# Order of work at the end of the last mLSTM head: first four output-projection weights split inside the head

**Profile.** The page is one execution under the profiler, slowest core; times in us unless marked ns, Lnnn a source line. Parts: engine busy times, 40 slices in busy tenths (PEclk is TensorE's granted clock), DMA queues, the critical chain, the costliest instruction groups (busy, mean ns, idle before and its releaser), DMA issues.

```text
span 2577.2 us, 44437 instructions
## 1 busy us (share of the span) xinstructions
PE 2455.7 (95%) x18877; PEld 2318.5 (90%) x18877; DVE 1374.4 (53%) x1814; ACT 772.9 (30%) x1049; POOL 357.5 (14%) x494
## 2 busy tenths in 40 slices
PE   7999999999889999999999999989988879999999
PEld 6999999999689999999999999788555479999998
DVE  4343334577565443334334438531888855766654
ACT  3222223443323222223222223224333322222222
POOL 1000000232001223000000000001211102444432
PEclk9999999999889999999999999999999899999999
DMA  3333334232114554322333323221444426888975
GB/s 107 90 90 90 103 90 138 75 93 68 45 45 146 163 162 113 99 83 83 95 91 99 93 81 90 66 59 46 148 147 147 148 73 198 283 300 295 301 241 167
DMA packets 444569, 325.18 MB, mean 126 GB/s; under 512 B 14713, under 2 KB 391845, under 8 KB 444301
## 3 DMA queue, kind: packets, MB, share of 16 engines
q1 hardware_dynamic: 427512, 274.90, 36.3%
q0 software_dynamic: 13232, 42.10, 4.5%
q10 hardware_dynamic: 3728, 6.87, 0.8%
HBM read 278.95 MB, written 44.99 MB: 126 GB/s over the span
## 4 chain that ended last, share of the span: by engine, by line
PE 85%; DVE 9%; ACT 2%; issue 2%; DMA 1%; POOL 0%; SPq 0%; DVEq 0%; ACTq 0%; POOLq 0%
PE ps L1918 71%; PE ps L2393 3%; PE ps L2184 2%; PE ps L2367 1%; PE ps L2223 1%; PE ps L2021 1%; DVE m_qcs L1683 1%; PE ps L2321 1%; DMA m_c_ring<-in_state_mlstm_C 1%; PE ps L2338 1%; DVE m_w_lo L1170 1%; PE ps L1982 0%; PE ps L2294 0%; ACT m_w_hi L699 0%; PE ps L2306 0%
## 5 line engine op out<-in xcount | busy, mean ns | idle before, releaser
L1918 PE MATMUL ps<-m_n_hi,m_w_hi 128*128 128x260 f32 x3808 | 774.5, 285 | 12.4 <-DVE m_w_lo L1170 11.5
L1918 PE MATMUL ps<-m_n_hi,m_w_lo 128*128 128x260 f32 x3808 | 770.9, 284 | 0.0
L1918 PE MATMUL ps<-m_n_lo,m_w_hi 128*128 128x260 f32 x3808 | 769.8, 284 | 0.0
L1918 PEld LDWEIGHTS ps<-m_n_hi,m_w_hi 128*128 128x128 f32 x3808 | 591.4, 190 | 16.0 <-DVE m_w_lo L1170 8.9
L1170 DVE TENSOR_TENSOR m_w_lo<-m_w_raw,m_w_hi 128x1024 fp32r<-128x1024 f32 (+1 forms) x312 | 409.0, 1311 | 365.9 <-ACT m_w_hi L699 361.2
L1918 PEld LDWEIGHTS ps<-m_n_hi,m_w_lo 128*128 128x128 f32 x3808 | 591.0, 190 | 0.0
L1918 PEld LDWEIGHTS ps<-m_n_lo,m_w_hi 128*128 128x128 f32 x3808 | 589.6, 190 | 0.0
L699 ACT ACTIVATE m_w_hi<-m_w_raw 128x1024 fp32r<-128x1024 f32 (+1 forms) x312 | 347.6, 1114 | 237.4 <-PE ps L1918 226.3
L1918 PE MATMUL ps<-m_h_hi,m_w_hi 128*128 128x260 f32 x1408 | 283.9, 283 | 0.0
L1918 PE MATMUL ps<-m_h_hi,m_w_lo 128*128 128x260 f32 x1408 | 283.1, 282 | 0.0
L1918 PE MATMUL ps<-m_h_lo,m_w_hi 128*128 128x260 f32 x1408 | 282.5, 282 | 0.0
(11 more groups left out here) (430 smaller groups left out, 2607.8 us busy)
## 6 DMA issues: line engine op xcount, KB each, us to landing
m_w_raw<-in_ffn_w_gate SPq DMA_DIRECT2D x88, 512.0 KB, 3.8
m_w_raw<-in_ffn_w_up SPq DMA_DIRECT2D x88, 512.0 KB, 3.8
m_w_raw<-in_ffn_w_down SPq DMA_DIRECT2D x64, 704.0 KB, 4.6
m_c_ring<-in_state_mlstm_C SPq DMA_DIRECT2D x128, 256.0 KB, 3.1
m_u_ring<-in_state_mlstm_C SPq DMA_DIRECT2D x128, 256.0 KB, 6.0
out_C_s<-m_u_ring POOLq DMA_DIRECT2D x128, 256.0 KB, 5.5
m_w_raw<-in_ev_w_in SPq DMA_DIRECT2D x32, 512.0 KB, 4.0
m_w_raw<-in_ml_w_in SPq DMA_DIRECT2D x32, 512.0 KB, 4.0
```

Of the source, the lines that this page charges most:

```text
L1918: last = mm(out[:, t, :], w[:, j % 2, c], r[:, k0 + k, t * HT:(t + 1) * HT], start=start and k == 0 and n == 0, stop=stop and k == kt - 1 ...
```

**Timings so far.**

- time, median of 3: 2576.56 us (2573.9 to 2580.11)
- the profiled execution: its time, its span: 2578.97 us, 2577.2 us
- TensorE busy: 2455.7 us (95%)
- VectorE busy: 1374.4 us (53%)
- ScalarE busy: 772.9 us (30%)
- GpSimd busy: 357.5 us (14%)
- chain that ended last, by engine: PE 85%, DVE 9%, ACT 2%, issue 2%, DMA 1%

**Task.**

```python
def odd_mixer(h, C0, n0, m0, conv0, w_in, conv_w, conv_b, wq, wk, wv, w_ig, b_ig, w_fg, b_fg, norm_g, skip, w_down):
    ...
    hc, C, n, m = mlstm_scan(rs(q), rs(k) * (M_DH ** -0.5), rs(v), ig, lf, C0.astype(f32), n0.astype(f32), m0.astype(f32))
    hc = head_norm(hc, norm_g, True).reshape(B, T, M_INNER) + skip.astype(f32) * xc.astype(f32)
    y = (hc * jax.nn.silu(z.astype(f32))).astype(h.dtype) @ w_down
    return y, C, n, m, conv_new
```

**Patch.** On ScalarE the first four `o_high` and the first two squares of the last head move ahead of the wait for the last head's `o_n`. On VectorE the first four `o_low` move between the last head's `divide`s and `samples`; the `y_full` and `y_low` of the last head move ahead of the sample chain's steps. On TensorE `square_sum` stands after one unit instead of three, `gather` after two instead of five, and `sample_columns` after five instead of eight. The instructions themselves stay as they are.

```diff
@@ -1101,33 +1101,32 @@
                 new_state(h, 3)
                 act.wait_ge(*reach("o_den", h + 1))
                 nc.scalar.activation(m_e, ps[:, 4, :], ACT.Abs).then_inc(S("o_ab"), 1)
+                if h == NH - 1:
+                    for i in range(OS):
+                        o_high(i)
+                    square_h(h, 0)
+                    square_h(h, 1)
                 act.wait_ge(*reach("o_n", h + 1))
                 nc.scalar.activation(npo[:, 4 * h:4 * h + 4], ps[:, 6, 0:4], ACT.Copy).then_inc(S("o_ne"), 1)
 
 
             p = NH - 1
-            square_h(p, 0)
-            square_h(p, 1)
-            o_high(0)
-            o_high(1)
             square_h(p, 2)
             square_h(p, 3)
-            o_high(2)
-            o_high(3)
+            o_high(4)
             root(p)
-            o_high(4)
-            sample_rows(p)
-            sample_square(p)
             o_high(5)
             y_high(KM - 4)
+            sample_rows(p)
+            y_high(KM - 3)
+            sample_square(p)
+            o_high(6)
             sample_root(p)
-            o_high(6)
-            y_high(KM - 3)
+            y_high(KM - 2)
+            y_high(KM - 1)
             o_high(7)
-            y_high(KM - 2)
             o_high(8)
             sample_high(p)
-            y_high(KM - 1)
             act.wait_ge(S("n_tr"), 1)
             nc.scalar.activation(npt[:, :], ps[0:NH * 4, 6, 0:P], ACT.Copy).then_inc(S("n_out"), 1)
             nc.scalar.activation(n_tok, ps[0:NS * NH, 7, :], ACT.Copy).then_inc(S("n_out"), 1)
@@ -1836,39 +1835,41 @@
                 link(v.reciprocal(m_e, m_e))
                 divide(h, 0)
                 divide(h, 1)
+                if h == NH - 1:
+                    o_low(0)
+                    o_low(1)
                 divide(h, 2)
                 samples(h, 4)
                 divide(h, 3)
+                if h == NH - 1:
+                    o_low(2)
+                    o_low(3)
                 samples(h, 5)
 
             p = NH - 1
-            o_low(0)
             samples(p, 6)
-            o_low(1)
             samples(p, 7)
-            o_low(2)
             variance(p)
-            o_low(3)
+            o_low(4)
             dve.wait_ge(*reach("o_sd", NH))
             link(v.reciprocal(rstd[:, 0:TP], rstd[:, 0:TP]))
-            o_low(4)
-            sample_center(p)
             y_full(KM - 4)
             o_low(5)
-            sample_variance(p)
             y_full(KM - 3)
             y_low(KM - 4)
-            o_low(6)
-            sample_scale(p)
+            sample_center(p)
             y_full(KM - 2)
             y_low(KM - 3)
+            sample_variance(p)
+            o_low(6)
+            y_full(KM - 1)
+            sample_scale(p)
+            y_low(KM - 2)
+            y_low(KM - 1)
             o_low(7)
             sample_y(p)
-            y_full(KM - 1)
-            y_low(KM - 2)
             o_low(8)
             sample_low(p)
-            y_low(KM - 1)
             dve.wait_ge(*reach("c_q", 2 * NH))
             acc_clear(X_STAGE["out_o"])
             for i, (d, q) in enumerate(OUT_O):
@@ -2396,16 +2397,15 @@
 
             p = NH - 1
             pe.wait_ge(*reach("o_yl", 4 * (NH - 1) + NH - 1))
-            for i in range(3):
-                out_unit(i)
+            out_unit(0)
             square_sum(p)
-            for i in range(3, 5):
-                out_unit(i)
+            out_unit(1)
             gather(p, 1)
-            for i in range(5, 8):
+            for i in range(2, 5):
                 out_unit(i)
             sample_columns(p)
-            out_unit(8)
+            for i in range(5, 9):
+                out_unit(i)
             pe.wait_ge(S("s_y"), NH)
             pe.wait_ge(*reach("o_v", NH))
             pe.wait_ge(*reach("o_ne", NH))
```

**After the run.** Change in run time: -0.19%.

| | before | after |
|---|---|---|
| time, median of 20 | 2576.61 us (2573.33 to 2581.25) | 2571.33 us (2568.57 to 2576.66) |
| ratio | | 0.9981, 95% interval 0.9975 to 0.9988 |
| span of the profiled execution | 2577.2 us | 2568.5 us |

A forecast was written before the change was run, and what follows sets the result against it. TensorE was taken to bound the stretch and what follows; 6.6 us of first gap plus some 6 us of later gaps, less 5 to 6 us of new waits, gave 7 us net, 2576.6 to 2569.6 (stated 2569.8), range 2565 to 2575.

The forecast's parts named there:

- TensorE is what binds there: From the last head's end through the nine units and transposes: a shift of the end reaches the kernel's end nearly whole.
- The first gap: TensorE idle 2048.8 to 2055.4 before unit 0: splitting four weights in ScalarE's idle time removes 6.6 us.
- The waits that take its place: TensorE idles about 5 us at `gather` for the last `samples`, then waits at `sample_columns` for VectorE until about 2081.5.
- The end of the nine units: Four units behind `sample_columns` take 11.6 plus 2.9 us, to 2096; about 7 us earlier than before.
- the sum: Over TensorE's stretch: 6.6 us first gap and some 6 us later gaps removed, about 5 to 6 us waits added; 7 us net.
- later waits removed: TensorE's gaps after the first one, in the nine units: some 6 us of them removed.
- new waits added: TensorE at `gather` and `sample_columns`: about 5 to 6 us of waiting added.
- slow beginnings behind the two new waits: Units 2 to 4 behind `gather` take about 11.4 us; four units behind `sample_columns` take 11.6 plus 2.9 us.
- The strongest way to slower: Waits before `gather` and `sample_columns` keep later units at low clock, 5.2 us each, not 2.9; 2582 us; slower had 0.05.

The follow-up runs named there:

- the kernel with the chains' order alone: Kernel before with only VectorE's and ScalarE's new order of norm and sample steps, four weights split late, TensorE's order as before: 2571.8 us, ratio 0.9981.

**Why the prediction was mostly right, and which step failed.**

**The time.** Forecast was a gain of 7 us, to 2569.8 us (2565 to 2575), with 0.62 on faster by over 0.2%; measured were 5.3 us less, 2571.33 us, ratio 0.9981 (0.9975 to 0.9988). (The working ends at 2569.6, the last line says 2569.8.) Direction and range held. The saving, 0.19%, lies just inside the bound of 0.2% that was thought likely to be passed, and the interval reaches over it on both sides. In the stretch that the change touches the saving is 6.1 us (54.8 to 48.7).

**TensorE is what binds there, and a shift reaches the end.** The path was said to run over TensorE, so that a shorter stretch shows in the time. Held: from the end of the transposes to the end of the span it is 473.6 us before and 474.9 after, so 1.3 us of the 6.1 were not kept in this pair of executions. In eight executions of eight kernels that part takes 473.1 to 476.0 us, so 1.3 us are within its scatter; what they are was not settled.

**The first gap goes.** The split of the first four weights was to fill idle time of ScalarE, so that TensorE starts unit 0 at once. Held as an event: the weights, asked for at 2032.0, are rounded from 2036.7 on while ScalarE had been idle, and unit 0 follows the head at once instead of 6.6 us later.

**The waits that take its place.** Held: forecast were about 5 us idle at the gather and a wait at `sample_columns` until 32.7 us into the stretch; measured were 6.2 us, and 33.3 us (2078.24 less 2044.92), with 7.0 us idle. The gather came at 14.7 us into the stretch, where the end of the last `samples` before stands for 14.0 (2062.80 less 2048.80); the last `samples` now also waits 1.6 us for its state blocks. The end of the nine units was set for 47.2 us into the stretch (2096 less 2048.8), and they ended at 48.1 (2093.05 less 2044.92), 0.9 us later: the columns began 0.6 us later, their own four matmuls took 1.1 us that had been left out, and the four units behind them took 13.7 us where 14.5 had been set. These 0.9 us are the difference between a saving of 7.0 us and the 6.1 us measured.

**The failed step: the sum, and where it puts the gain.** The sum booked 6.6 us of first gap as the largest saving, some 6 us of later waits removed, and 5 to 6 us of new waits added. The first term is not what the time was won with. Without the early split, and all else as changed, the 6.6 us gap is back and the stretch takes 49.0 us instead of 48.7; the early split alone gives 1.1 us in the stretch and none in the time (2576.0 us, ratio 1.0008, 0.9997 to 1.0018). A gap at the front is worth nothing while a later wait ends at the same time with or without it. Here that is the wait for the columns, which start at 33.3 us with the early split and at 33.7 without, because VectorE's own work sets them: it waits 1.8 us before them in the one kernel and not at all in the other. The other terms were mis-sized too. The later waits before, all removed, were 11.5 us and not 6. The new ones were 14.7 us and not 5 to 6; the prediction's own times, 5 us at the gather and 2075 to 2081.5 at the columns, make 11.5. And 2.7 us less busy time stand in no term. The errors cancel in part: 18.1 us removed less 14.7 added is 3.4 us of idle time, and with the 2.7 us that makes 6.1. So the total came near 7 partly by luck, while the forecast times of the gather, the columns and the end came near by the reading of VectorE's work.

**The main cause of the measured gain is the order of work on VectorE and ScalarE.** With this part alone, the split late and TensorE's order as before, the kernel takes 2571.8 us (ratio 0.9981, 0.9972 to 0.9990), and the stretch 48.8 us: 6.0 of the 6.1 us. The prediction gave this no term of its own. Before, VectorE came to `sample_center` at 2073.2 and stood for 4.9 us until the gather's row was there, with the `y_full` steps and the low part of unit 5's weights behind it in its program:

```profile
2072.47 0.69 DVE L1784 TENSOR_TENSOR m_o_lo<-m_o_raw,m_o_hi 128x512 fp32r<-128x512 f32 x1
2078.02 0.69 DVE L1736 TENSOR_REDUCE m_s<-m_h 128x1 f32<-128x512 f32 x1 [4.86 <-ACT m_h L1012]
```

In the whole change VectorE does a `y_full` there, and `sample_center` (L1735) follows without a wait:

```profile
2066.47 0.69 DVE L1783 TENSOR_TENSOR m_o_lo<-m_o_raw,m_o_hi 128x512 fp32r<-128x512 f32 x1
2067.07 0.75 DVE L1694 SCALAR_TENSOR_TENSOR m_tmp<-m_xm,m_vec,m_rstd 128x512 f32<-128x512 f32 x1
...
2069.86 0.68 DVE L1735 TENSOR_REDUCE m_s<-m_h 128x1 f32<-128x512 f32 x1
```

With the order of VectorE and ScalarE changed alone this wait is gone as well, and what TensorE gains by it comes in two parts, 3.8 us less idle and 2.2 us less busy. A wait of 4.9 us stays, but at unit 6 instead of unit 5; gone are the 1.0 us at unit 4, 2.8 of the 4.1 us at unit 8, and with these the third slow beginning of the clock (below). VectorE's and ScalarE's orders were not tried apart.

Moving just the first two `y_full`, their neighbours and unit 5's split ahead of that wait shortened the stretch by 3.7 us (to 51.1), though its time, 2575.7 us, could not be told from before. The other 2.3 us need the later moves too. The wait that differs most is unit 8's, 4.1 us without them and 1.3 us with them; that the last `y_full`, now ahead of the wait for the columns, is what shortens it was not tested by itself.

**Where the early split's gain went.** It is real, but TensorE's new order spends it. With the split and the chains' order, and TensorE's order as before, the stretch takes 44.8 us and the kernel 2568.4 us (ratio 0.9962, 0.9948 to 0.9976); the new order on TensorE gives 3.9 us of that back. Of its moves, the one of `sample_columns` from behind unit 7 to behind unit 4 is the costly one: TensorE stands for 7.0 us until VectorE's `sample_scale` is done, though unit 5's weights were ready before the wait began. With that one move undone the stretch takes 43.7 us and the kernel 2565.5 us (ratio 0.9956, 0.9943 to 0.9970), 11.1 us less in the stretch than before. The gather's wait of 6.1 us stays there.

**Clock.** Forecast were slow beginnings behind the two new waits, and they came. The granted clock of 0.50 is the level of 1.2 GHz. Before, it holds for 5.4, 5.8 and 3.6 us of work behind the three long waits (6.6, 4.9 and 4.1 us idle):

```profile
2055.40:2060.80 5.40, 5.37 (x25) 5.40 (x26) 4.98 (x7) 0.54 (x2) 1.07 (x1) 0.50 0.62 198
2082.20:2088.00 5.80, 5.75 (x26) 5.76 (x27) 5.63 (x11) 1.93 (x5) 0.00 (x0) 0.50 0.22 66
2098.40:2102.00 3.60, 3.60 (x17) 3.60 (x18) 1.14 (x3) 0.00 (x0) 0.00 (x0) 0.53 0.24 73
```

After, it holds for 3.7 us behind the gather's wait (2059.6 to 2063.3), and behind that for the columns:

```profile
2078.20:2084.00 5.80, 5.76 (x27) 5.76 (x28) 3.57 (x10) 1.32 (x4) 0.00 (x0) 0.50 0.30 90
2084.00:2093.60 9.60, 9.60 (x80) 9.25 (x79) 0.00 (x0) 0.00 (x0) 0.00 (x0) 1.00 0.00 0
```

There are three such beginnings before, two after, one with the columns put back, and TensorE's busy time for the same matmuls falls with them: 36.7, 34.0 and 32.1 us. The other five kernels agree: 37.0 us with three beginnings, 34.3 to 34.7 us with two. So of the 6.1 us 2.7 are less busy time, which goes with the clock, and 3.4 less idle time. Every wait of 4.1 us or more in the eight stretches was followed by such a beginning, and none of those of 0.8 to 2.7 us was. The Trainium skill, in TensorE: Matmul & The Clock Gate, section "HAM oscillation — how this bites in real kernels", describes the same pattern: matmul work that stops again and again for a long wait on its next operands resumes each time at a throttled clock; the traces here agree for the waits of 4.1 us and more. The strongest way to slower in the prediction, the low clock kept for all units behind the waits, did not happen: the granted clock is back at 1.00 from 2084 on.

**What to carry to other kernels.**

In a program where each engine keeps its order, read a gap together with the waits behind it: closing the 6.6 us gap alone gave 1.1 us of the stretch and nothing in the time. Put steps that wait for another engine behind all work that is already ready, on the bottleneck and on the engine that feeds it: that gave 6.0 us in the order of VectorE and ScalarE, and 5.0 us on TensorE where `sample_columns` was put back behind three more units. Test the parts of a reordering separately, also combined: here the early split was worth 4.0 us of the stretch with TensorE's old order and no more than 0.3 us with its new one.

**What the runs showed of the hardware.**

GpSimd's additions of the squares can slow VectorE's work beside them. In the kernel after, two `o_low` that begin within an addition (2045.80 to 2047.09) take 2.00 us, and a `TENSOR_SCALAR` of 128x512 that begins within the next (2047.95 to 2049.35) takes 1.48 us; without an addition beside it, it takes 0.48:

```profile
2046.24 2.00 DVE L1783 TENSOR_TENSOR m_o_lo<-m_o_raw,m_o_hi 128x512 fp32r<-128x512 f32 x2
2048.16 1.48 DVE L1679 TENSOR_SCALAR m_qcs<-m_c_ring,m_mqs 128x512 f32<-128x512 f32 x1
...
2052.12 0.48 DVE L1679 TENSOR_SCALAR m_qcs<-m_c_ring,m_mqs 128x512 f32<-128x512 f32 x1
```

Two `o_low` with GpSimd idle, in the kernel with the chains' order alone:

```profile
2071.39 1.28 DVE L1784 TENSOR_TENSOR m_o_lo<-m_o_raw,m_o_hi 128x512 fp32r<-128x512 f32 x2
```

Not every overlap costs VectorE time. In the kernel after, two other `o_low` begin at 2040.46, before an addition at 2041.28, and also take 1.28 us; that addition took 1.58 us, the next two 1.29 and 1.40.

The Trainium skill, in GPSIMD Engine Reference, section "1. Specifications", says that GpSimd's SBUF interfaces are shared with VectorE, with contention for instructions in a 2-port mode or with two SBUF inputs; the `o_low`, which have two SBUF inputs, agree with 2.00 against 1.28 us. Cause and price of this were not tested by a run of their own.
